# The final norm of the second token half, taken apart: raw chunks turned during the down projection, the root factor applied per token afterwards

### What is the reference?

```python
def rmsnorm(x, g):
    xf = x.astype(F32)
    y = xf * lax.rsqrt(jnp.mean(xf * xf, axis=-1, keepdims=True) + EPS)
    return (y * g.astype(F32)).astype(x.dtype)

def swiglu(h, w_gu, w_down):
    gt, up = jnp.split(h @ w_gu, 2, axis=-1)
    return (jax.nn.silu(gt) * up) @ w_down

# last sub-layer of the last layer, then the outputs
xp = xp + 0.5 * sub_gate(mp, 2) * swiglu(sub_in(xp, g, mp, 2), w_gu, w_down)
xs = xs + 0.5 * sub_gate(ms, 2) * swiglu(sub_in(xs, g, ms, 2), w_gu, w_down)
y_prompt = rmsnorm(xp, final_g)
y_sample = rmsnorm(xs, final_g)
```

### What was edited?

For the second token half, in the last down projection:

- VectorE multiplies each new chunk of `xT` by `final_g` into one of three buffers `weighed` (`dve_weigh`).
- TensorE, behind down chunk `do`, handles chunk `do - 1`: four matmuls with one column of ones that sum its squares into column `c` of bank 7, one value per token, tokens on partitions (`pe_token_sums`), and four transposes of `weighed` into banks 3 to 6, one bank per token block (`pe_turn_weighed`). These replace one 512-column summing matmul per chunk.
- Banks 3, 4 and 5 are taken out of the ring from the start of the second half, beside 6 and 7. Down chunks and the first half's output tiles share banks 0, 1 and 2.
- After four chunks the four banks are copied unscaled to `ylast` (`act_raw`, `dve_raw`), and chunks 4 to 7 are turned into them.
- After the last chunk Ln and Exp run on 128x4 values, and the root factor, now one value per partition, is applied by ScalarE and VectorE: from PSUM for chunks 4 to 7, in place in SBUF for chunks 0 to 3.

```diff
             for tt in range(TT):
+                if f == 3 and tt == 1:
+                    banks.skip.update((3, 4, 5))
                 for do in range(DC):
...
                     elif tt == 1 and do == 0:
                         pe_sumsq(s + 1, 0, 7)
+                    elif f == 3 and tt == 1:
+                        pe_token_sums(do - 1)
+                        pe_turn_weighed(do - 1)
...
                     if f == 3 and tt == 1 and 2 <= do < 6:
                         pe_y(do - 2)
+
+        def pe_token_sums(do):
+            s = N_FIN
...
+            PE.wait_ge(squared[s], DC + do + 1)
+            for c in range(4):
+                mm = PE.matmul(ps[7][:, c:c + 1], sq[do % 4][:, c * 128:(c + 1) * 128], ones_b[:, 0:1],
+                               start=(do == 0 and c == 0), stop=(do == DC - 1 and c == 3))
+            mm.then_inc(sq_summed[s], 1)
+
+        def pe_turn_weighed(do):
+            PE.wait_ge(weighed_at, do + 1)
+            if do == 4:
+                PE.wait_ge(raw_lo, 2)
+                PE.wait_ge(raw_hi, 2)
+            for c in range(4):
...
+                mm = PE.transpose(ps[3 + c][:, (do % 4) * 128:(do % 4 + 1) * 128],
+                                  weighed[do % 3][:, c * 128:(c + 1) * 128], ident[:])
+            mm.then_inc(weighed_turned, 1)
...
-            pe_sumsq(N_FIN, 1, 7)
-            for tc in range(4, 8):
-                pe_y(tc)
+            pe_turn_weighed(7)
+            pe_token_sums(7)
...
+        def act_raw(c):
+            ACT.wait_ge(weighed_turned, 4)
+            ACT.activation(out=ylast[c][:, 0:512], in_=ps[3 + c][:], func=AF.Copy).then_inc(raw_lo, 1)
+
+        def act_last():
+            s = N_FIN
+            ACT.wait_ge(sq_summed[s], 2 * DC)
+            ACT.activation(out=rtok[:], in_=ps[7][:, 0:4], func=AF.Ln, bias=eps_sb[:, 0:1],
+                           scale=1.0 / D).then_inc(token_rstd, 1)
+            ACT.wait_ge(token_rstd, 1)
+            ACT.activation(out=rtok[:], in_=rtok[:], func=AF.Exp, scale=-0.5).then_inc(token_rstd, 1)
+            ACT.wait_ge(token_rstd, 2)
+            ACT.wait_ge(weighed_turned, 8)
+            for c in range(3):
+                ACT.activation(out=ylast[c][:, 512:1024], in_=ps[3 + c][:], func=AF.Identity,
+                               scale=rtok[:, c:c + 1]).then_inc(last_lo, 1)
...
-            act_norm(s + 1, 1)
+            act_norm(s + 1, 1, f < 3)
...
-            for tc in range(4, 8):
-                act_y(tc)
+            act_last()
...
+        def dve_weigh(do):
+            if do >= 3:
+                DVE.wait_ge(weighed_turned, do - 2)
+            DVE.wait_ge(x_new[N_FIN - 1], DC + do + 1)
+            DVE.tensor_scalar_mul(out=weighed[do % 3][:], in0=xT[:, do, half(1)],
+                                  scalar1=fg_sb[:, do:do + 1]).then_inc(weighed_at, 1)
+
+        def dve_raw(c):
+            DVE.wait_ge(weighed_turned, 4)
+            DVE.tensor_copy(out=ylast[c][:, 0:512], in_=ps[3 + c][:]).then_inc(raw_hi, 1)
+
+        def dve_last():
+            DVE.wait_ge(token_rstd, 2)
+            for c in (0, 1, 2, 3):
+                if c < 2:
+                    DVE.wait_ge(raw_lo, c + 1)
+                DVE.tensor_scalar_mul(out=ylast[c][:, 0:512], in0=ylast[c][:, 0:512],
+                                      scalar1=rtok[:, c:c + 1]).then_inc(last_hi, 1)
+                if c == 1:
+                    DVE.wait_ge(weighed_turned, 8)
+                    DVE.tensor_scalar_mul(out=ylast[3][:, 512:1024], in0=ps[6][:],
+                                          scalar1=rtok[:, 3:4]).then_inc(last_hi, 1)
...
                 dve_resid(s, key, 1, do)
...
+                if s + 1 == N_FIN:
+                    dve_weigh(do)
                 if s + 1 == N_FIN and 3 <= do < 7:
                     dve_y(do - 3)
+                if s + 1 == N_FIN and do == 4:
+                    dve_raw(2)
+                    dve_raw(3)
...
-            for dc in range(DC):
-                dve_fin(1, dc)
-            for tc in range(4, 8):
-                dve_y(tc)
+            dve_last()
...
+            for c in range(4):
+                SP.wait_ge(last_lo, [1, 2, 3, 3][c])
+                SP.wait_ge(last_hi, [1, 2, 4, 5][c])
+                SP.dma_start(out=y_out[(4 + c) * 128:(5 + c) * 128, :], in_=ylast[c][:]).then_inc(y_outs[c], 16)
```

More of the change, by code:

```diff
@@ L196, in build_program @@
         y_hi = sem("y_hi")
+        weighed_at = sem("weighed_at")
+        weighed_turned = sem("weighed_turned")
+        raw_lo = sem("raw_lo")
+        raw_hi = sem("raw_hi")
+        token_rstd = sem("token_rstd")
+        last_lo = sem("last_lo")
+        last_hi = sem("last_hi")
         xT = sb("xT", [128, DC, T], F32)
@@ L230, in build_program @@
         rc = sb("rc", [128, 8], F32)
+        rtok = sb("rtok", [128, 4], F32)
         sq = [sb(f"sq{i}", [128, H], BF16) for i in range(4)]
@@ L290, in build_program @@
                         sqx = [sb(f"sqx{i}", [128, H], BF16, es2) for i in range(4)]
+                with contextlib.ExitStack() as es:
+                    ylast = [sb(f"ylast{i}", [128, D], F32, es) for i in range(4)]
+                    weighed = [sb(f"weighed{i}", [128, H], F32, es) for i in range(3)]
                 with contextlib.ExitStack() as es:
@@ L580, in pe_ffn @@
                         pe_y(do - 2)
+        def pe_token_sums(do):
+            s = N_FIN
+            if do == 0:
+                _, _, freed = banks.take(("ss", s, 1), fixed=7, counts=False)
+                if freed:
+                    PE.wait_ge(*freed)
+            PE.wait_ge(squared[s], DC + do + 1)
[9 more added lines that the diff above has]
+            for c in range(4):
+                if do == 0:
+                    _, _, freed = banks.take(("ylast", c), fixed=3 + c, counts=False)
+                    if freed:
+                        PE.wait_ge(*freed)
+                mm = PE.transpose(ps[3 + c][:, (do % 4) * 128:(do % 4 + 1) * 128],
+                                  weighed[do % 3][:, c * 128:(c + 1) * 128], ident[:])
+            mm.then_inc(weighed_turned, 1)
         def pe_y(tc):
@@ L1046, in act_norm @@
                     act_y(dc - 3)
+                if s == N_FIN and dc == 4:
+                    act_raw(0)
+                    act_raw(1)
                 if s == N_ATT:
@@ L1054, in act_y @@
             ACT.wait_ge(s_full, n)
-            if tc >= 4:
-                ACT.wait_ge(y_outs[tc % 4], 16)
             ACT.activation(out=ytok[tc % 4][:, 0:512], in_=p[:], func=AF.Copy).then_inc(y_lo, 1)
@@ L1379, in dve_y @@
             DVE.wait_ge(s_full, n)
-            if tc >= 4:
-                DVE.wait_ge(y_outs[tc % 4], 16)
             DVE.tensor_copy(out=ytok[tc % 4][:, 512:1024], in_=p[:]).then_inc(y_hi, 1)
@@ L1894, in sp_program @@
                 SP.dma_start(out=nv_out[tc * 128:(tc + 1) * 128, :], in_=kvst[tc // 4][:, tc % 4, 256:512]).then_inc(kv_out, 16)
-            for tc in range(8):
+            for tc in range(4):
                 SP.wait_ge(y_lo, tc + 1)
                 SP.wait_ge(y_hi, tc + 1)
-                SP.dma_start(out=y_out[tc * 128:(tc + 1) * 128, :], in_=ytok[tc % 4][:]).then_inc(y_outs[tc % 4], 16)
+                SP.dma_start(out=y_out[tc * 128:(tc + 1) * 128, :], in_=ytok[tc][:]).then_inc(y_outs[tc], 16)
+            for c in range(4):
+                SP.wait_ge(last_lo, [1, 2, 3, 3][c])
+                SP.wait_ge(last_hi, [1, 2, 4, 5][c])
+                SP.dma_start(out=y_out[(4 + c) * 128:(5 + c) * 128, :], in_=ylast[c][:]).then_inc(y_outs[c], 16)
             SP.wait_ge(st_outs, 16)
```

### Where does the old version spend its time?

One profiled execution on the slowest core, in us unless ns is written; L12 is line 12 of the kernel. 1 busy time (PEld: TensorE's weight loads), 2 busy tenths in 40 slices (PEclk: granted clock), 3 DMA queues, 4 the chain that ended last, 5 costly groups with the idle time before them and its releaser, 6 DMA issues.

```text
span 1430.6 us, 21264 instructions; the slowest of 8 cores (1427.1 to 1430.6 us)
## 1 busy us (share of the span) xinstructions
PE 1290.7 (90%) x7590; PEld 644.8 (45%) x7702; DVE 534.8 (37%) x897; ACT 546.9 (38%) x720; POOL 119.9 (8%) x229
## 2 busy tenths in 40 slices
PE   4799999956667999999999999998899999999996
PEld 3344444422223444444444444455666644444443
DVE  3411111247887531121232222157655443121123
ACT  3611111358897631111331112144688753111112
POOL 2111100001111100000001111110000010000000
PEclk9799999978776999999999999999899999999998
DMA  8999860216787954541338998950200347452002
GB/s 193 170 174 156 142 115 8 37 30 83 106 132 133 176 112 81 102 85 30 61 58 137 163 157 141 175 90 15 60 2 2 60 69 122 80 102 42 1 15 103
DMA packets 41661, 133.13 MB, mean 93 GB/s; under 512 B 7704, under 2 KB 10960, under 8 KB 41432
## 3 DMA queue, kind: packets, MB, share of 16 engines
q0 software_dynamic: 33168, 119.81, 50.8%
q1 hardware_dynamic: 7664, 11.73, 2.5%
q10 hardware_dynamic: 728, 0.23, 0.1%
HBM read 245.22 MB, written 6.32 MB: 176 GB/s over the span
## 4 chain that ended last, share of the span: by engine, by line
PE 76%; ACT 11%; DVE 7%; issue 5%; DMA 1%; ACTq 1%; DVEq 0%
PE pss L527 40%; PE pss L560 20%; PE pss L738 3%; PE pss L880 3%; PE pss L905 2%; PE pss L836 2%; ACT s_hT L1022 2%; PE pss L502 1%; DVE s_xn L1356 1%; PE pss L623 1%; PE pss L469 1%; ACT s_ra L1128 1%; ACT s_ra L1122 1%; ACT s_tm L1131 1%; PE pss L636 1%
## 5 line engine op out<-in xcount | busy, mean ns | idle before, releaser
L527 PE MATMUL pss<-s_hT,s_unit 128*128 128x512 bf16 x2757 | 609.8, 380 | 12.2 <-ACT s_hT L1022 5.5
L527 PEld LDWEIGHTS pss<-s_hT,s_unit 128*128 128x128 bf16 x2816 | 274.3, 98 | 338.5 <-issue 15.1
L560 PE MATMUL pss<-s_act,s_unit 128*128 128x512 bf16 x1375 | 310.8, 379 | 1.8
L1424 DVE TENSOR_TENSOR s_act<-s_sg,pss 128x512 bf16<-128x512 f32 x176 | 120.7, 688 | 468.9 <-PE pss L527 439.6
L1069 ACT ACTIVATE s_sg<-pss 128x512 f32<-128x512 f32 x176 | 104.3, 596 | 454.8 <-PE pss L527 454.8
L560 PEld LDWEIGHTS pss<-s_act,s_unit 128*128 128x128 bf16 x1408 | 137.2, 98 | 162.3
L1004 ACT ACTIVATE s_sq<-s_xT 128x512 bf16<-128x512 f32 x104 | 63.7, 627 | 280.0 <-DVE s_xT L1373 273.0
L1373 DVE SCALAR_TENSOR_TENSOR s_xT<-pss,s_coefg,s_xT 128x512 f32<-128x512 f32 x96 | 70.7, 749 | 236.7 <-PE pss L560 214.0
L1209 ACT ACTIVATE s_PT<-pss,s_maskb 128x1024 bf16<-128x1024 f32 x96 | 103.1, 1111 | 26.7 <-PE pss L880 26.4
L1855 POOL DMA_DIRECT2D s_unit<-ffn_w_gu x88 | 46.8, 540 | 518.5 <-PE pss L527 206.0
L623 PE MATMUL pss<-s_hT,s_unit 128*128 128x512 bf16 x253 | 67.4, 430 | 9.1 <-ACT s_hT L1022 7.4
(11 more groups left out here) (159 smaller groups left out, 834.9 us busy)
## 6 DMA issues: line engine op xcount, KB each, us to landing
s_unit<-ffn_w_gu POOLq DMA_DIRECT2D x88, 512.0 KB, 9.3
s_unit<-mod_w POOLq DMA_DIRECT2D x72, 512.0 KB, 11.2
s_unit<-ffn_w_down POOLq DMA_DIRECT2D x32, 704.0 KB, 7.5
s_xtok<-xin SPq DMA_DIRECT2D x8, 512.0 KB, 11.7
s_unit<-lru_w_in POOLq DMA_DIRECT2D x16, 256.0 KB, 6.7
y<-s_ytok SPq DMA_DIRECT2D x8, 512.0 KB, 2.7
s_unit<-att_w_qkv POOLq DMA_DIRECT2D x6, 512.0 KB, 13.9
s_unit<-lru_w_out POOLq DMA_DIRECT2D x4, 512.0 KB, 8.1
```

What stands on the lines that cost most here:

```text
L527: mm = PE.matmul(ps[b][:], sv[:, dc, g, :], hT[:, dc, half(tt)], start=(dc == 0), stop=(dc == DC - 1))
L560: mm = PE.matmul(ps[b][:], sv[:, fc, :], act[tt][:, fc, :], start=(fc == 0), stop=(fc == FC - 1))
L1424: DVE.tensor_tensor(out=act[tt][:, j, :], in0=sg[k % 4][:], in1=p[:], op=ALU.mult).then_inc(prod_at[f], 1)
```

### What were the times without the change?

| what | us |
|---|---|
| device time, median of 3 runs (1432.51 to 1432.78) | 1432.74 |
| span of the profiled execution, slowest core (all: 1427.1 to 1430.6) | 1430.6 |
| last down matmul of the chain ends | 1410.93 |
| from there to the last instruction | 19.67 |
| scaling of the second half on VectorE, from 1414.81 | 5.39 |
| turning of the second half on TensorE, 32 transposes, from 1420.32 | 5.5 |
| 8 transposes between two down chunks, share of the chain | 0.87 |
| one summing matmul between two down chunks, share of the chain | 0.22 |

### What did the forecast say?

TensorE bounds until the last down chunk, then one 19.67 us serial chain; 9.8 us gained against 10.7 lost (2.4, 1.1 and about 7.2) makes 0.9 us slower, 1433.5 us, range 1429.0 to 1437.0.

### Did it help?

Change in run time: +0.2%.

The changed kernel takes 1435.76 us, the kernel before beside it 1432.76 us (medians of 16 runs each). The ratio is 1.002, with a 95% interval of 1.0012 to 1.0028: slower by about 0.2%, or 3 us. In some runs the cores of one die had a lower TensorE clock; these runs are in the two medians just given (without them 1435.42 and 1432.54 us) and in no ratio and no other median of this text.

A forecast was written before the change was run, and what follows sets the result against it.

The forecast's parts named there:

- no measurable change as the likeliest case: Whole kernel: time within 0.2% of before, chance 0.58; faster by more 0.22, slower by more 0.20.
- 9.8 us gained in the tail: Behind the last down matmul: the 19.67 us serial chain shrinks to end at about +9.8 us.
- 10.7 lost in the loop: TensorE's second-half down chunks: 2.4 us added work, 1.1 us stall at chunk 1, about 7.2 us bank waits.
- The bank waits: Before output tiles 1, 2, 3 and the last down chunk: TensorE waits 1.7 to 1.8 us each, about 7.2 us.
- The wait for chunk 1's square: TensorE at chunk 1: stalls about 1.1 us, as the square waits for VectorE to finish scaling the first half.
- The added TensorE work: Chunks 0 to 6: each trades a 0.22 us sum for 0.12 of small matmuls and 0.44 of transposes, +2.4 us.
- The chain up to the factor: Tail: residual to +0.86, square to +1.6, four one-column matmuls, Ln 0.29, Exp 0.2; factor at about +3.0 us.
- the scalings: Tail on VectorE: four at up to 0.54 us and one at 0.69 from PSUM, ending near +5.9 us.
- the last store: End of the tail: finishes 3.87 us after the last copy, as before, so the end is at about +9.8 us.
- The rival that the bank waits cost half or nothing: Ring of three banks: banks come free sooner; 1430 us at half, 1426.5 with all gone; no separate chance given.

### Why was the prediction right, and where its terms were off?

**What decided the outcome.** The kernel became about 3 us slower because the loop over the last eight down chunks grew by 11.1 us (38.35 to 49.45) while the tail behind it shrank by 8.3 (19.67 to 11.36). The largest part of the loop's growth, 7.5 us, is waits for PSUM banks: with only three banks left in the ring, TensorE waited four times until ScalarE had copied an output tile of the first token half, a copy that stood in ScalarE's program behind the square of the chunk just made. With these copies (and VectorE's) put ahead of the square and the residual, and nothing else touched, the loop fell to 41.94 us and the kernel from 1.002 of the kernel before to 0.997 (0.9956 to 0.9984). The same narrow ring put alone into the kernel before made it slower by 1% (1447.59 us against 1432.98).

**The forecast of 0.9 us slower, with no measurable change as the likeliest case.** The direction held and the time, 1435.76, lies within the range of 1429.0 to 1437.0. The change came out at the bound of 0.2% and not well inside it, where 0.58 of the chances had been put. The forecast set 9.8 us gained in the tail against 10.7 lost in the loop; 8.3 and 11.1 were measured, so both sides erred toward too fast and nothing cancelled between them. (19.67 less a tail of 9.8 is 9.9 and not 9.8; the slip is of 0.1 us.)

**The bank waits, forecast at about 7.2 us.** Right in mechanism, place and size: the trace shows four waits, three before output tiles and one before the last down chunk, 1.69 us each by the records and 1.86 with the time in which the records overlap. Taking them away shortened the loop by 49.45 - 41.94 = 7.5 us. The forecast came from asking, for each bank, which engine empties it and what stands before that in the engine's own program; ScalarE's long idle time does not show that it can help.

**The wait for chunk 1's square, which can begin only when VectorE has scaled the first half, forecast at 1.1 us.** 1.2 us in the trace, and it remains when the bank waits are gone.

**The added TensorE work, forecast at 2.4 us.** Without the bank waits the loop is still 41.94 - 38.35 = 3.6 us longer than before. Less the 1.2 us wait that leaves 2.4 us. It fits the timelines: the four one-column matmuls start 0.10 us before the four transposes, these take 0.47 us to the next work, and the summing matmul that they replace took 0.22. Seven chunks at 0.35 us are 2.4 us.

**The chain up to the factor, forecast to end at +3.0 us, and the scalings at +5.9.** 2.96 and 5.46 us, but the first of these ends agrees in part by luck, as the chain was not the one forecast. The forecast went from the residual over the square (+1.6), four one-column matmuls, Ln and Exp, whose stated times add up to +2.2; it named nothing for the other 0.8 us. In the trace the sums of the last chunk did not wait for the square, which ended at +1.6: they stand in TensorE's program behind the last four transposes, and these waited for VectorE's multiplication by `final_g`. The chain was residual, multiplication (0.50 us, ending at +1.45), transposes (0.63, ending at +2.22), sums (0.09), Ln (0.27) and Exp (0.21). VectorE's scaling in SBUF was put at up to 0.54 us and took 0.48 on average, from PSUM 0.74. The Trainium skill, "VectorE: DVE Perf Modes", section "The perf-mode tier table", gives a scaling of fp32 data by a scalar twice the rate in SBUF and says that a PSUM operand loses it; these two times agree with it in direction.

**The term that was mis-sized: the last store, forecast at 3.87 us from the last copy as before.** It took 5.9 (1429.10 to 1435.0), 2.0 us more; the last scaling ended 0.4 us earlier than forecast (+5.46, not +5.9), so the tail ended at +11.4 and not at +9.8. These 1.6 us are most of the difference between the forecast 0.9 and the 2.8 us of the traces. I took the time from the last copy to the end in the kernel before as fixed. There, VectorE's copies of the second half began 1.7, 1.0 and 0.9 us apart, and the stores overlapped with them. After the change all four blocks are ready within 1.6 us (1427.5 to 1429.1), 512 KB each, and move at 398 to 408 GB/s. Four times 524,288 bytes at 405 GB/s are 5.2 us: by an estimate from these numbers, the end is set by when the first block starts to move and how many bytes there are, and not by the last scaling. With each of the last stores cut to half its bytes, the other half left out of the output, the time from the last scaling to the end was 3.1 us, and the kernel fell from 1.002 to 0.9997 of the kernel before. The Trainium skill, "DMA: Bandwidth & Descriptors", section "Where 436 GB/s comes from", puts the ceiling of the ports at 435 GB/s and a core's share of HBM at about 358. The trace's 398 to 408 lies under the first and over the second; here the measurement decides. Whether another core moved data in the same slices is not shown.

**The rival that the bank waits cost half or nothing (1430 or 1426.5 us).** It fell: all four waits were there in full. Only with the copies put first did they vanish, and then the median was 1428.6 us, 2 us over the 1426.5 that I had put on this case; the tail, 1.6 us longer than I had put it, is most of that.

### What carries over to other kernels?

When a change takes PSUM banks out of a ring, list for each remaining bank who empties it and which instruction stands before that copy in the engine's program; a copy that could run during the next matmul group but stands behind something that needs the group's result can hold TensorE until it is done. Here that was 1.86 us at each of four places, and placing both engines' copies first gave 7.5 us back. When a tail's arithmetic is shortened so that several stores become ready together, price the end by their bytes and the rate seen, and take the later of that and the last copy's own store time.

### What did the runs show of the hardware?

Waits of nearly equal length had very different costs. In the changed kernel TensorE was idle 1.69 us by the records at each of its four waits for a PSUM bank, and the granted clock stayed at 1.00 from 1385 to 1420 us on all eight cores. Core 3 in the first of these waits and behind it (length, busy us of each engine, then the clock, DMA share, GB/s):

```profile
1392.80:1394.50 1.70, 0.02 (x1) 0.05 (x1) 1.36 (x3) 1.12 (x2) 0.00 (x0) 1.00 0.00 0
1394.50:1395.40 0.90, 0.90 (x9) 0.89 (x10) 0.00 (x0) 0.00 (x0) 0.00 (x0) 1.00 0.13 55
```

With the same ring of three banks put alone into the kernel before, it was idle 2.05 us at each of four such waits, and after some of them, not all, the clock fell to half: on cores 6 and 7 after three, on core 0 of the same execution after two, where 22 matmuls took 6.60 and 6.59 us and not 4.91. Each of these two was 1.7 us more of matmul time. It did not always fall when work came back: on core 0 the 8 transposes behind the second wait ran at 1.00 (1397.6 to 1398.5 us), and the matmuls behind them at 0.59 (1398.5 to 1400.0). Waits of the same 2.05 us left the clock at 1.00 in other places of the same core, and the two kernels differ in what TensorE does around the waits, so the length of the idle time was not shown to be the cause; it stays open. The Trainium skill, "TensorE: Matmul & The Clock Gate", section "A second HAM failure mode: psum-queue depth-cycling", tells of a kernel whose TensorE idled briefly between groups while it went through PSUM banks, and whose clock went back and forth for it; the run with the narrow ring in the kernel before agrees with it (core 6: 0.50 between 1393.4 and 1395.1 us), the changed kernel's 1.00 does not show it.
